# Gate and up products of a two-model fp32 chain: every second pair as a two by two block product with seven block products

## The chip, the cores and the metric

The kernel runs on one core of one Trainium2 chip. The metric is the device time of one execution in microseconds. It computes in fp32 by splitting each operand in a high and a low part of type fp32r and multiplying three times (high by high, high by low, low by high), so one 128 x 128 block of weights costs three matmuls.

## The reference, cut to what matters

Two models run one after the other on x of 512 tokens by 1024 features: two layers with a feed-forward, a mixer and a second feed-forward, and then two layers with a mixer and a convolutional feed-forward. All six feed-forwards have the inner width 2816 and the same shape of work:

```python
x = x + 0.5 * _swiglu(_rms_norm(x, norm_ffn1[l]), ffn1_w_gate[l], ffn1_w_up[l], ffn1_w_down[l])

def conv_ffn(h, w_up, conv_w, conv_b, w_down):
    T = h.shape[1]
    a, b = jnp.split(h @ w_up, 2, axis=-1)
    a_pad = jnp.pad(a, ((0, 0), (CONV_WIDTH_2 - 1, 0), (0, 0)))
    a = sum(a_pad[:, j:j + T] * conv_w[j] for j in range(CONV_WIDTH_2)) + conv_b
    return (jax.nn.silu(a) * b) @ w_down
```

`_swiglu` is silu(h @ gate) * (h @ up) @ down. Each norm divides a token by the root of the mean square of its features; the kernel multiplies by the gain before a product and by rstd behind it.

## The kernel before, in words

Features lie on the 128 partitions and the 512 tokens along the free axis, so x is 8 chunks of 128 x 512 (`KD` = 8) and the inner width is 22 chunks (`KF` = 22). `Core.chain` (L338) runs a list of products one after another: `gated` (gate and up of 22 pairs), `residual` (down, w_out, a_out, b_out: 8 tiles added to x) and `projected` (w_in, a_in, w_kv, w_mem, b_in). There are five chains, with the mixers between them: feed-forward 1, w_in of layer 0; w_out, feed-forward 2 of layer 0, feed-forward 1, w_in of layer 1; w_out, feed-forward 2, a_in, w_mem; a_out, conv feed-forward, w_kv, w_mem, b_in; b_out, conv feed-forward.

All four engines walk through the same list of tiles in one fixed order each, tied by semaphores:

- SP loads a tile of weights into one of four raw slots (L403), once the tile four before is multiplied. In a projected product, behind its load 5, it also loads what the next phase needs (`beside`, L420): masks, and in b_in w_ck and w_cv.
- ScalarE makes the high part of the next tile (`split_hi`, L483), then serves the present one: rstd (L488, L490), Silu (L851 or L853), the high part of the hidden chunk (L855), or in a residual the high part of the next source (L824) and the square (L826).
- VectorE makes the low part of the next tile (`split_lo`, L534), then waits for the present one: in a pair it scales gate and up by rstd (L865, L866), multiplies (L878) and makes the low part (L880), with three tap operations in a conv feed-forward (L871 to L875). In a residual it writes x (L832), multiplies by the next gain (L836), makes the low part of the source (L838) and adds the squares (L844).
- TensorE (L453 to L455) does 8 chunks x 3 matmuls of 512 columns for each part of a pair, 48 in all, or 24 for a tile of 8 chunks, and 22 x 3 for a down tile in two loads of 11 chunks. Behind the first part of a normed product it multiplies the sum of squares by ones (L463).

So VectorE's split of tile u + 1 stands in its program behind all that it does for tile u - 1. w_mem has a source of 256 tokens, and its matmuls 256 columns. The long loops are hardware loops (`repeat`); projected products are written out.

## Time and profile before

| | us |
|---|---|
| median of 3 runs | 3426.49 (3425.42 to 3429.34) |
| span of the profiled execution | 3422.6 |
| TensorE busy | 3326.1 |
| VectorE busy | 1746.2 |
| ScalarE busy | 1271.6 |

The page gives the profiled execution by its span, from the first instruction to the last, and has no separate time for it; the runs' median stands 3.9 us above the span. Busy times are of instructions that overlap, so a busy TensorE need not be at its peak. A wait is put down to the engine whose signal came last.

### The profile page before, as it was taken

How to read it: one execution, taken by the hardware profiler on the slowest of the kernel's cores; microseconds unless marked ns; L12 is line 12 of the kernel's file. 1: busy time of each engine (PE TensorE's matmuls, PEld its weight loads, DVE VectorE, ACT ScalarE, POOL GpSimd, SP SyncE). 2: the span in 40 equal slices, each digit the busy share in tenths (PEclk: the TensorE clock that was granted, in tenths of full speed). 3: DMA queues.
4: the chain of work that ended last, by engine and by line, in shares of the span. 5: the costliest groups of instructions: out<-in, count | busy, mean ns of one | idle time of the engine just before them, and what ended most of it. 6: DMA issues, size and time to landing. Idle time of an engine off the chain costs nothing. (4 is left out here: it accounts for less than half of the span.)

```text
span 3422.6 us, 52494 instructions
## 1 busy us (share of the span) xinstructions
PE 3326.1 (97%) x21166; PEld 2725.5 (80%) x21166; DVE 1746.2 (51%) x2634; ACT 1271.6 (37%) x1871; POOL 334.0 (10%) x277
## 2 busy tenths in 40 slices
PE   7999999899999999999999999989999998899998
PEld 5888879788888888878878888877888876678886
DVE  4444365564443444355474443456665354766652
ACT  3222356742223222245753232335233242643221
POOL 0000224500000000051610000010000001400000
PEclk9999999999999999999999999999999999999999
DMA  3233320033332223231013332322323241023232
GB/s 112 93 97 104 110 80 10 15 102 98 93 106 91 94 96 105 92 104 38 16 62 98 94 104 97 124 68 74 98 94 108 87 138 72 14 93 97 93 109 76
DMA packets 73608, 295.76 MB, mean 86 GB/s; under 512 B 8160, under 2 KB 9056, under 8 KB 72288
## 3 DMA queue, kind: packets, MB, share of 16 engines
q1 hardware_dynamic: 73440, 293.32, 26.1%
q8 instruction: 131, 2.15, 0.3%
q14 instruction: 37, 0.30, 0.0%
HBM read 291.19 MB, written 2.10 MB: 86 GB/s over the span
## 5 line engine op out<-in xcount | busy, mean ns | idle before, releaser
L453 PE MATMUL bank<-src_hi,tile_hi 128*128 128x512 f32 x2736 | 1078.7, 394 | 6.0 <-DVE tile_lo L534 4.7
L455 PE MATMUL bank<-src_hi,tile_lo 128*128 128x512 f32 x2736 | 1065.8, 390 | 0.0
L454 PE MATMUL bank<-src_lo,tile_hi 128*128 128x512 f32 x2736 | 1065.6, 389 | 0.0
L534 DVE TENSOR_TENSOR tile_lo<-raw_tiles,tile_hi 128x1024 fp32r<-128x1024 f32 (+1 forms) x486 | 625.2, 1311 | 75.6 <-ACT tile_hi L483 59.3
L453 PEld LDWEIGHTS bank<-src_hi,tile_hi 128*128 128x128 f32 x2736 | 514.2, 188 | 126.2 <-issue 12.5
L454 PEld LDWEIGHTS bank<-src_lo,tile_hi 128*128 128x128 f32 x2736 | 514.4, 188 | 111.7 <-issue 6.7
L455 PEld LDWEIGHTS bank<-src_hi,tile_lo 128*128 128x128 f32 x2736 | 514.3, 188 | 107.9
L483 ACT ACTIVATE tile_hi<-raw_tiles 128x1024 fp32r<-128x1024 f32 (+1 forms) x486 | 526.1, 1111 | 69.1 <-DMA raw_tiles<-in_b_in 34.3
L453 PE MATMUL bank<-hid_hi,tile_hi 128*128 128x512 f32 x1312 | 510.8, 389 | 0.2
L454 PE MATMUL bank<-hid_lo,tile_hi 128*128 128x512 f32 x1312 | 510.5, 389 | 0.0
L455 PE MATMUL bank<-hid_hi,tile_lo 128*128 128x512 f32 x1312 | 510.4, 389 | 0.0
L453 PEld LDWEIGHTS bank<-hid_hi,tile_hi 128*128 128x128 f32 x1312 | 246.3, 188 | 54.3 <-DVE tile_lo L534 3.5
L455 PEld LDWEIGHTS bank<-hid_hi,tile_lo 128*128 128x128 f32 x1312 | 246.3, 188 | 51.3
L454 PEld LDWEIGHTS bank<-hid_lo,tile_hi 128*128 128x128 f32 x1312 | 246.3, 188 | 51.1
L851 ACT ACTIVATE temps<-temps 128x512 f32<-128x512 f32 x88 | 55.8, 634 | 575.9 <-DVE temps L865 575.9
L865 DVE TENSOR_TENSOR temps<-bank,temps 128x512 f32<-128x512 f32 x88 | 60.8, 691 | 406.1 <-PE bank L455 406.1
L832 DVE SCALAR_TENSOR_TENSOR x_res<-bank,x_res 128x512 f32<-128x512 f32 (+1 forms) x80 | 55.3, 691 | 402.9 <-PE bank L455 402.9
L824 ACT ACTIVATE src_hi<-temps 128x512 fp32r<-128x512 f32 (+1 forms) x72 | 45.6, 634 | 543.3 <-DVE temps L836 543.3
L569 DVE TENSOR_TENSOR big<-bank,hspace 128x512 f32<-128x512 f32 x78 | 54.0, 692 | 201.2 <-PE bank L455 183.7
L880 DVE TENSOR_TENSOR hid_lo<-temps,hid_hi 128x512 f32 (+1 forms) x132 | 91.4, 693 | 120.2 <-ACT hid_hi L855 120.2
L853 ACT ACTIVATE temps<-temps,par 128x512 f32<-128x512 f32 x44 | 31.9, 725 | 288.8 <-DVE temps L875 288.8
L855 ACT ACTIVATE hid_hi<-temps 128x512 f32 (+1 forms) x132 | 83.6, 634 | 121.8 <-DVE temps L878 121.8
(343 smaller groups left out, 3170.7 us busy)
## 6 DMA issues: line engine op xcount, KB each, us to landing
raw_tiles<-in_gu SPq DMA_DIRECT2D x264, 512.0 KB, 3.5
raw_tiles<-in_down SPq DMA_DIRECT2D x96, 704.0 KB, 4.1
raw_tiles<-in_w_in SPq DMA_DIRECT2D x46, 512.0 KB, 3.5
raw_tiles<-in_a_in SPq DMA_DIRECT2D x17, 512.0 KB, 3.5
raw_tiles<-in_w_out SPq DMA_DIRECT2D x16, 512.0 KB, 3.5
raw_tiles<-in_w_mem SPq DMA_DIRECT2D x16, 512.0 KB, 3.5
masks<-in_masks SPq DMA_DIRECT2D x4, 1948.0 KB, 8.1
raw_tiles<-in_b_in SPq DMA_DIRECT2D x9, 512.0 KB, 3.6
```

What stands on the lines that cost most here:

```text
L453: nc.tensor.matmul(bank, wh, hi[:, kk, 0:p.n], start=(kk == 0), stop=False)
L454: nc.tensor.matmul(bank, wh, lo[:, kk, 0:p.n], start=False, stop=False)
L455: mm = nc.tensor.matmul(bank, wl, hi[:, kk, 0:p.n], start=False, stop=last and (p.kind == "gated" or s == p.h - 1))
L483: nc.scalar.activation(self.tile_hi[:, t, 0:kc * P], self.tile_raw[:, t, 0:kc * P], ACT.Copy).then_inc(hi_ready, 1)
L534: v.tensor_tensor(self.tile_lo[:, t, 0:kc * P], self.tile_raw[:, t, 0:kc * P], self.tile_hi[:, t, 0:kc * P].bitcast(F32), ALU.subtract).th ...
L569: v.tensor_tensor(p.dst[:, p.place(i), 0:p.n], p.banks_of(banks, k)[0], self.rstd_of(p), ALU.mult).then_inc(bank_free, 1)
L824: nc.scalar.activation(chunk(self.src_hi, i), self.temps[:, 4 + k % 2, :], ACT.Copy).then_inc(own["next_hi"], 1)
L832: v.scalar_tensor_tensor(chunk(self.x, i), p.banks_of(self.banks, k)[0], float(p.factor), chunk(self.x, i), ALU.mult, ALU.add).then_inc(ow ...
L851: nc.scalar.activation(one, one, ACT.Silu).then_inc(own["activated"], 1)
L855: nc.scalar.activation(chunk(self.hid_hi, i), prod, ACT.Copy).then_inc(own["hid_hi_ready"], 1)
L865: v.tensor_tensor(gate, bank[0], rstd, ALU.mult).then_inc(own["gate_ready"], 1)
L880: v.tensor_tensor(chunk(self.hid_lo, i), prod, chunk(self.hid_hi, i).bitcast(F32), ALU.subtract).then_inc(own["hid_ready"], 1)
```

## The change

Each feed-forward is cut in two halves of 11 pairs: gate and up of the first half, its down product, gate and up of the second, its down product (8 tiles of 11 chunks each). The levelling of the up part by rstd moves behind the down product (`by_rstd`). A pair's gate and up tiles come in one load of 1 MB, laid out as four blocks of 4 chunks. In every second pair (`blocked`; 4 and 6 of the halves of the first feed-forward, 5 and 6 of the others) gate and up, by the two halves of the tokens, are made as a two by two block product with seven products instead of eight. Four sums of weight blocks are formed and split again (`add_weights`, `split_sums_hi`, `split_sums_lo`), and four sums of source blocks (`turn_chunk`), which the five residual products ahead of a first half build with each second tile; in the opening they are built beside the first two pairs. Each block product (`product`) has 4 chunks x 3 matmuls of 256 columns, and partial results are kept by ScalarE (`keep_carried`, `keep_first`, `keep_late`) and added by VectorE. Raw slots fall from four to three, slots of the high parts from four to two, so the high part of a tile now also waits until the tile two before is multiplied. Hardware loops are written out.

```diff
+FIRST_BLOCKED, EARLY_BLOCKED, LATE_BLOCKED = (3, 5, 7, 9), (1, 3, 5, 7, 9), (0, 2, 4, 6, 8, 10)
+def feed_forward(up, down, layer, factor, next_gain, taps=None, tap_bias=None, opens=False):
+    half = KF // 2
+    out = []
+    for part in range(2):
+        blocked = LATE_BLOCKED if part else FIRST_BLOCKED if opens else EARLY_BLOCKED
+        out.append(Product("gated", (up, layer * KF + part * half, KD), half, "x", same_norm=part == 1, blocked=blocked, offset=part * half, taps=taps, tap_bias=tap_bias))
+        out.append(Product("residual", (down, layer * 2 * KD + part, half), KD, "hid", stride=2, factor=factor, by_rstd=True,
+                           next_gain=next_gain if part else None, squared=part == 1))
+    return out
...
-    SLOTS = 4
-    SLOT = 11 * P
+    SLOTS = 3
+    SLOT = 4 * QUARTER
...
-        self.tile_hi = at("tile_hi", [P, self.SLOTS, self.SLOT], self.AT_SPLIT, F32R)
+        self.tile_hi = at("tile_hi", [P, 2, self.SLOT], self.AT_HI, F32R)
...
+                    if u >= prefetched:
+                        if u >= R:
+                            sp.wait_ge(unit_done, u - R + 1)
+                        n = self.SLOT if p.kind == "gated" else kc * P
+                        sp.dma_start(self.tile_raw[:, u % R, 0:n], self.weight_part(name, at, p.stride * p.tile(i))).then_inc(landed[u % R], 16)
...
+                    pe.wait_ge(sum_split, 2 * s + 1)
+                    product(carried, combined, 0, lambda j: turn(j, 3), True, turned=True).then_inc(multiplied, 1)
+                    pe.wait_ge(tile_split, u + 1)
+                    product(first_bank, straight, 0, lambda j: source(j, 0), True, of=0).then_inc(multiplied, 1)
+                    product(single[0], straight, 1, lambda j: source(4 + j, 0), True, of=1).then_inc(multiplied, 1)
+                    pe.wait_ge(kept, 4 * s + 1)
+                    product(carried, combined, 1, lambda j: source(4 + j, 1), False, of=1).then_inc(multiplied, 1)
+                    pe.wait_ge(sum_split, 2 * s + 2)
+                    pe.wait_ge(kept, 4 * s + 2)
+                    product(first_bank, combined, 2, lambda j: turn(j, 0), False, turned=True).then_inc(multiplied, 1)
+                    pe.wait_ge(read_out, 2 * s + 1)
+                    product(single[1], straight, 2, lambda j: turn(j, 2), True, turned=True).then_inc(multiplied, 1)
+                    pe.wait_ge(read_out, 2 * s + 2)
+                    product(first_bank, combined, 3, lambda j: turn(j, 1), False, turned=True).then_inc(unit_done, 1)
...
+                def split_hi(u):
+                    act.wait_ge(landed[u % R], 16 * (u // R + 1))
+                    if u >= 2:
+                        act.wait_ge(unit_done, u - 1)
+                    nc.scalar.activation(self.tile_hi[:, u % 2, 0:width(u)], self.tile_raw[:, u % R, 0:width(u)], ACT.Copy).then_inc(hi_ready, 1)
+                def split_sums_hi(u):
+                    for half in range(2):
+                        act.wait_ge(added_up, 4 * nth(u) + 3 + half)
+                        at = slice(2 * half * QUARTER, 2 * (half + 1) * QUARTER)
+                        nc.scalar.activation(self.sum_hi[:, at], self.sum_raw[:, at], ACT.Copy).then_inc(sum_hi_ready, 1)
...
+                for u, (p, i) in enumerate(units):
+                    if u < last:
+                        split_hi(u + 1)
+                    if p.in_blocks(i):
+                        self.keep_carried(act, own, u, p, i)
+                        if is_pair(u - 1):
+                            self.hidden_hi(act, own, *units[u - 1])
+                        self.keep_first(act, own, u, p, i)
+                        self.keep_late(act, own, u, p, i)
+                    else:
+                        if is_pair(u - 1):
+                            self.hidden_hi(act, own, *units[u - 1])
+                        if in_blocks(u + 1):
+                            split_sums_hi(u + 1)
+                    if i == 0 and p.normed:
+                        rstd_now(p)
+                    if source == "x" and u < 2:
+                        for j in (2 * u, 2 * u + 1):
+                            self.turn_hi_half(act, own, self.open_turns[:, :], j, j)
...
+                for u, (p, i) in enumerate(units):
+                    if is_pair(u - 1):
+                        self.multiply_gate(dve, own, u - 1, *units[u - 1])
+                    if in_blocks(u + 1):
+                        self.add_weights(dve, own, landed[(u + 1) % R], u + 1, *units[u + 1])
+                    if u < last:
+                        split_lo(u + 1)
+                    if is_pair(u - 1):
+                        self.hidden_lo(dve, own, *units[u - 1])
+                    if p.in_blocks(i):
+                        self.first_half(dve, own, u, p, i)
+                        self.scale_gate(dve, own, u, p, i)
+                        continue
+                    if p.kind == "gated":
+                        if source == "x" and u < 2:
+                            for j in (2 * u, 2 * u + 1):
+                                self.open_turn(dve, own, j)
+                        split_sums_lo(u + 1, 0)
+                        split_sums_lo(u + 1, 1)
+                        self.scale_straight(dve, own, u, p, i)
+                        continue
+                    split_sums_lo(u + 1, 0)
+                    if p.kind == "residual":
+                        self.add_residual(dve, own, p, i, u, lambda u=u: split_sums_lo(u + 1, 1))
...
+    def add_weights(self, dve, own, landed, u, p, i):
+        v, s, R = self.nc.vector, self.nth_blocked[p.pairs + i], self.SLOTS
+        added_up = own["added_up"]
+        raw = lambda block: self.tile_raw[:, u % R, block * QUARTER:(block + 1) * QUARTER]
+        total = lambda block: self.sum_raw[:, block * QUARTER:(block + 1) * QUARTER]
+        dve.wait_ge(landed, 16 * (u // R + 1))
+        if s:
+            dve.wait_ge(own["multiplied"], self.before_blocked(s - 1) + 1)
+        v.tensor_tensor(total(0), raw(3), raw(2), ALU.add).then_inc(added_up, 1)
+        if s:
+            dve.wait_ge(own["multiplied"], self.before_blocked(s - 1) + 5)
+        dve.wait_ge(added_up, 4 * s + 1)
+        v.tensor_tensor(total(2), total(0), raw(0), ALU.subtract).then_inc(added_up, 1)
+        dve.wait_ge(added_up, 4 * s + 2)
+        v.tensor_tensor(total(1), raw(1), total(2), ALU.subtract).then_inc(added_up, 1)
+        if s:
+            dve.wait_ge(own["unit_done"], self.unit_blocked[s - 1] + 1)
+        v.tensor_tensor(total(3), raw(0), raw(3), ALU.subtract).then_inc(added_up, 1)
...
+    def keep_carried(self, act, own, u, p, i):
+        n = p.pairs + i
+        s, before = self.nth_blocked[n], self.multiplied_before[n]
+        if n >= 2:
+            act.wait_ge(own["hid_ready"], n - 1)
+        if i < 2 and p.after_turns:
+            act.wait_ge(own["turned"], p.turns + KD // 2)
+        act.wait_ge(own["multiplied"], before + 1)
+        self.nc.scalar.activation(self.kept_halves(n)[1], self.pair_banks(u)[1], ACT.Copy).then_inc(own["kept"], 1)
...
+    def turn_chunk(self, dve, own, early, late, raw, j, n, between=None):
+        v, step = self.nc.vector, own["turn_step"]
+        half = lambda at, k: at[:, k * HALF:(k + 1) * HALF]
+        if n:
+            dve.wait_ge(own["turn_ready"], n)
+        v.tensor_tensor(half(raw, 3), half(early, 1), half(early, 0), ALU.subtract).then_inc(step, 1)
+        v.tensor_tensor(half(raw, 1), half(late, 1), half(early, 1), ALU.subtract)
+        dve.wait_ge(step, 2 * n + 1)
+        v.tensor_tensor(half(raw, 0), half(late, 1), half(raw, 3), ALU.subtract).then_inc(step, 1)
+        dve.wait_ge(step, 2 * n + 2)
+        v.tensor_tensor(half(raw, 2), half(late, 0), half(raw, 0), ALU.subtract).then_inc(own["turned"], 1)
+        if between is not None:
+            between()
+        dve.wait_ge(own["turn_hi_ready"], n + 1)
+        v.tensor_tensor(self.turn_lo[:, j, :], raw, self.turn_hi[:, j, :].bitcast(F32), ALU.subtract).then_inc(own["turn_ready"], 1)
...
+    def add_residual(self, dve, own, p, i, u, between):
+        v, t, bank, levelled = self.nc.vector, p.tile(i), self.banks[u % 2], self.temps[:, 6, :]
+        one, squared = self.x[:, t, :], self.temps[:, 3, :]
+        dve.wait_ge(own["unit_done"], u + 1)
+        if p.by_rstd:
+            if p.added + i:
+                dve.wait_ge(own["x_added"], p.added + i)
+            v.tensor_tensor(levelled, bank[:, :], self.temps[:, 2, :], ALU.mult).then_inc(own["bank_free"], 1)
+            dve.wait_ge(own["bank_free"], self.frees[u])
+            v.scalar_tensor_tensor(one, levelled, float(p.factor), one, ALU.mult, ALU.add).then_inc(own["x_added"], 1)
+        else:
+            v.scalar_tensor_tensor(one, bank[:, :], float(p.factor), one, ALU.mult, ALU.add).then_inc(own["bank_free"], 1)
         if p.next_gain is not None:
+            dve.wait_ge(*self.x_ready(own, p, i, u))
+            fresh = self.temps[:, 4 + i % 2, :]
+            if p.paired_next() and i >= 2:
+                dve.wait_ge(own["turned"], p.turns + i // 2)
+            v.tensor_scalar(fresh, one, p.next_gain[:, t:t + 1], None, ALU.mult).then_inc(own["next_ready"], 1)
+            dve.wait_ge(own["next_hi"], p.fed + i + 1)
+            v.tensor_tensor(self.src_lo[:, t, :], fresh, self.src_hi[:, t, :].bitcast(F32), ALU.subtract).then_inc(own["src_ready"], 1)
+            if p.paired_next() and i % 2:
+                self.turn_chunk(dve, own, self.temps[:, 4, :], fresh, self.turns_raw, i // 2, p.turns + i // 2, between)
+            else:
+                between()
         else:
+            between()
+        if p.squared:
+            dve.wait_ge(own["x_squared"], p.sums + i + 1)
+            if i == 0:
+                v.tensor_copy(self.squares, squared).then_inc(own["sum_done"], 1)
+            else:
+                dve.wait_ge(own["sum_done"], p.sums + i)
+                v.tensor_tensor(self.squares, self.squares, squared, ALU.add).then_inc(own["sum_done"], 1)
```

Not shown: `straight_pair`, which runs a pair as before with gate ahead of up; the additions of kept blocks (`first_half`, `scale_gate`, `multiply_gate`, 256 columns each); memory places, the counting of semaphores, the order of loads and of source chunks in residual tiles (0, 4, 1, 5, ...), and `open_source` and `open_turn`, which make the first source chunk by chunk without look-ahead and then its turned chunks.

## Rows read from the trace of the kernel before

**Rows 1.** The page: TensorE's busy time and its costliest kind of matmul

```profile
PE 3326.1 (97%) x21166; PEld 2725.5 (80%) x21166; DVE 1746.2 (51%) x2634; ACT 1271.6 (37%) x1871; POOL 334.0 (10%) x277
...
L454 PE MATMUL bank<-src_lo,tile_hi 128*128 128x512 f32 x2736 | 1065.6, 389 | 0.0
```

**Rows 2.** The line L865 up to 300 us: duration ns min/median/max, first and last start

```profile
L865 DVE TENSOR_TENSOR temps<-bank,temps x22: 690/692/692, 44.3 to 272.7; 128x512 f32<-128x512 f32 x22
```

**Rows 3.** TensorE's waits by releaser: us in total, times, longest

```profile
PE bank L300 <- ACT temps L315: 13.2, 1, 13.2
PE bank L453 <- DVE tile_lo L534: 13.2, 8, 3.4
```

**Rows 4.** VectorE's timeline in w_out: start us, us, line, [idle before <-releaser]

```profile
704.67 0.69 DVE L832 SCALAR_TENSOR_TENSOR x_res<-bank,x_res 128x512 f32<-128x512 f32 x1 [0.82 <-PE bank L455]
705.40 0.49 DVE L836 TENSOR_SCALAR temps<-x_res,par 128x512 f32<-128x512 f32 x1
706.58 0.69 DVE L838 TENSOR_TENSOR src_lo<-temps,src_hi 128x512 fp32r<-128x512 f32 x1 [0.70 <-ACT src_hi L824]
707.19 0.68 DVE L844 TENSOR_TENSOR temps<-temps 128x512 f32<-128x512 f32 x1
708.05 1.23 DVE L534 TENSOR_TENSOR tile_lo<-raw_tiles,tile_hi 128x1024 fp32r<-128x1024 f32 x1 [0.18 <-ACT tile_hi L483]
710.11 0.69 DVE L832 SCALAR_TENSOR_TENSOR x_res<-bank,x_res 128x512 f32<-128x512 f32 x1 [0.83 <-PE bank L455]
```

**Rows 5.** TensorE's timeline in w_mem: first and 24th matmul of a tile

```profile
2246.33 0.28 PE L453 MATMUL bank<-mem_hi,tile_hi 128*128 128x256 f32 x1
...
2249.09 0.28 PE L455 MATMUL bank<-mem_hi,tile_lo 128*128 128x256 f32 x1
```

**Rows 6.** ScalarE's timeline beside rows 4

```profile
705.92 0.63 ACT L824 ACTIVATE src_hi<-temps 128x512 fp32r<-128x512 f32 x1 [3.33 <-DVE temps L836]
...
706.98 1.04 ACT L483 ACTIVATE tile_hi<-raw_tiles 128x1024 fp32r<-128x1024 f32 x1
```

**Rows 7.** Groups by line and form: count, busy us, mean ns, idle before

```profile
L534 DVE TENSOR_TENSOR tile_lo<-raw_tiles,tile_hi 128x1408 fp32r<-128x1408 f32 x96 | 154.4, 1624 | 34.7 <-ACT tile_hi L483 34.1
...
L873 DVE SCALAR_TENSOR_TENSOR temps<-temps,par 128x512 f32<-128x512 f32 x44 | 33.0, 751 | 6.0 <-DVE temps L871 0.3
...
L810 DVE TENSOR_TENSOR mem_lo<-mem_temps,mem_hi 128x256 fp32r<-128x256 f32 x16 | 6.8, 423 | 1.8 <-ACT mem_hi L799 1.8
...
L483 ACT ACTIVATE tile_hi<-raw_tiles 128x1408 fp32r<-128x1408 f32 x96 | 131.2, 1375 | 19.9 <-DMA raw_tiles<-in_down 19.3
...
L799 ACT ACTIVATE mem_hi<-mem_temps 128x256 fp32r<-128x256 f32 x16 | 6.6, 410 | 32.0 <-DVE mem_temps L793 32.0
```

**Rows 8.** ScalarE's timeline behind a_out: rstd with its table loads

```profile
2385.47 0.69 ACT L488 ACTIVATE temps<-bank,const 128x512 f32<-128x512 f32 x1 [0.31 <-PE bank L463]
2386.18 1.28 ACT L490 ACT_TABLE_LOAD   x1
2387.47 0.63 ACT L490 ACTIVATE temps<-temps 128x512 f32<-128x512 f32 x1
```

**Rows 9.** TensorE's timeline: the first weight matmul

```profile
27.64 0.50 PE L453 MATMUL bank<-src_hi,tile_hi 128*128 128x512 f32 x1 [3.04 <-DVE tile_lo L534]
```

**Rows 10.** DMA issues: count, KB each, median us to landing

```profile
raw_tiles<-in_gu SPq DMA_DIRECT2D x264, 512.0 KB, 3.5
...
x_res<-in_x SPq DMA_DIRECT2D x1, 2048.0 KB, 7.6
```

**Rows 11.** Timelines in b_in: ScalarE at the landing of tile 6, TensorE behind it

```profile
2837.88 1.06 ACT L483 ACTIVATE tile_hi<-raw_tiles 128x1024 fp32r<-128x1024 f32 x1 [16.34 <-DMA raw_tiles<-in_b_in]
...
2840.25 0.50 PE L453 MATMUL bank<-src_hi,tile_hi 128*128 128x512 f32 x1 [1.61 <-DVE tile_lo L534]
```

**Rows 12.** Windows: length, busy PE, PEld, DVE, ACT, POOL, then granted clock, DMA share, GB/s

```profile
27.60:35.00 7.40, 6.06 (x15) 4.48 (x16) 7.20 (x13) 3.79 (x7) 0.00 (x0) 0.61 0.16 66
2835.00:2845.00 10.00, 8.39 (x38) 6.57 (x37) 3.95 (x4) 3.18 (x3) 0.00 (x0) 1.00 0.35 141
```

More of the change, by code:

```diff
@@ L178, in place, with paired_next, tile, in_blocks @@
         return i if self.order is None else self.order[i]
-    def banks_of(self, banks, k):
-        if self.kind == "gated":
-            return [banks[self.bank + 2 * (k % 2) + s][:, 0:self.n] for s in range(2)]
-        return [banks[self.bank + k % 2][:, 0:self.n]]
+    def paired_next(self):
+        return self.kind == "residual" and self.next_gain is not None and self.next.kind == "gated"
+    def tile(self, i):
+        return PAIRED[i] if self.kind == "residual" and self.next_gain is not None and self.paired_next() else i
+    def in_blocks(self, i):
+        return self.kind == "gated" and i in self.blocked
     def makes_beside(self, i):
@@ L433, in _, with sum_of_squares, tile @@
                 self.keep_awake(banks[3], 3)
-                for p in products:
+                def sum_of_squares(p):
+                    if p.source == "mem":
+                        pe.wait_ge(own["made_sum"], KD)
+                    elif p.sums:
+                        pe.wait_ge(sum_done, p.sums)
+                    nc.tensor.matmul(banks[7][:, 0:p.n], self.c("ones", P), self.squares_of(p), start=True, stop=True).then_inc(summed, 1)
+                def tile(u, p, i):
                     hi, lo = self.sources(p.source)
@@ L465, in _ @@
[L465 to L475 removed]
+                    bank = banks[u % 2][:, 0:p.n]
@@ L855, in open_gate @@
[L855 to L863 removed]
+            at = p.offset + i
```

617 lines of the change are left out of this document (343 added, 274 removed).

## The prediction

> **What bounds the kernel now.** The page first: TensorE is busy for 3326 of 3422.6 us [rows 1]. A busy share alone doesn't say that matmuls go at their own pace, so I looked at the spacing of the pairs: the first read of a pair's gate by VectorE (L865) comes 22 times from 44.3 to 272.7 us, so 228.4 / 21 = 10.876 us for a pair of 48 matmuls, 0.2266 us each, one behind the other [rows 2]. The list of waits says the same from the other side: over the whole kernel TensorE waited 13.2 us for split weights (tile_lo), its longest entry beside 13.2 us at the opening [rows 3]. Gated products, down products and w_in are thus bound by TensorE, and whatever takes matmul time out there comes out of the end. But so does anything that now makes TensorE wait. How much room there is for that, the DVE timeline of w_out shows: from one write of x (704.67) to the end of the next split of weights (708.05 + 1.23 = 709.28) VectorE takes 4.61 us of a tile of 24 x 0.2266 = 5.44 us [rows 4].
>
> **Term 1, the products.** 65 of the 132 pairs become blocked (4 + 6 in the first feed-forward, 5 + 6 in each of the other five). Seven products of 4 chunks and 3 matmuls are 84 matmuls of 256 columns in place of 48 of 512. The trace has that shape in w_mem: from 2246.33 to 2249.09 us lie 23 steps, 0.120 us each [rows 5]. That is more than half of 0.2266: both fit about 0.0133 us per matmul beside the columns. A blocked pair takes 84 x 0.120 = 10.08 us and saves 0.796 us; 65 of them save **51.7 us**. The break-even pace would be 10.876 / 84 = 0.1295 us. The Trainium skill (TensorE: Matmul & The Clock Gate, "Back-to-back issue gap") puts a warm isolated gap at N / 2.4 + 2.5 ns, which would be 0.109 and 0.216 us, and would save 1.2 us a pair, 77 us in all; the rows differ from it at both widths, so they decide and the sum takes nothing from the page.
>
> **Does a blocked pair run through?** Prices: a 256-column VectorE operation 0.42 us, a ScalarE copy of it 0.41; 512 columns 0.69 and 0.63; 1024 columns 1.23 and 1.05; 1408 columns 1.62 and 1.38 [rows 4, 6, 7]. By the slopes a 2048-column split is about 2.27 and 1.92 us, a 1536-column one 1.75 and 1.49 (estimates). A dependent operation starts 0.03 to 0.04 us behind the end of the former, an independent one 0.61 us behind the start of a 512 one [rows 4, 6]. Products end at 1.44, 2.88, ... 10.08 us. In a blocked pair ScalarE splits the next tile till 2.1, keeps the first block till 2.5, wanted by the fourth product at 4.3; VectorE ends the 2048-column split at 4.4, hid_lo at 5.0 and reads the third product by 5.4, wanted at 7.2. In the straight pair behind it come 1.3 us of closing, four sums (0 us at their overlap, 2.8 us as a chain), 1.7, 0.6 and twice 1.15 us of splits: done about 8.5 us in, wanted at 10.88. So nothing is late, and these sums cost nothing while that cover stands. With the taps (0.75 us for each of two [rows 7], 0.49 for the third) the copy is ready at 4.0 of 4.3 and the read at 6.85 of 7.2: hidden by 0.3 us. Bounds: 0 to 1 us for each of 22 tap pairs; I take 0. The bank is held no longer, as the next pair has other banks. The levelling by rstd moves from the up half to the down tiles; VectorE has 7.48 us for such a tile and needs about 3.5: 0.
>
> **Term 2, the turns, is the one that decides.** Ahead of five of the six first halves (w_out twice, a_out, b_out, and the down product ahead of layer 1's first feed-forward) each second residual tile also builds a turned chunk: four 256-column operations, a 1024-column copy on ScalarE, a 1024-column subtraction. All of it stands on VectorE ahead of the sum of squares, and so ahead of the split of the tile after next. From the write of x as 0: src_lo starts at 1.91 [rows 4]; four halves from 2.52 to 4.08; the copy to 5.16; the subtraction, whose follower starts at 6.34; squares; split from 6.95 to 8.18. TensorE wants it at 5.24 (a matmul is 0.39 us but its follower starts after 0.23 [rows 1, 2], so x is written 0.2 us after TensorE has gone on). That is 2.95 us late. The even tile behind starts at once and is ready at 12.7 of 13.6, so each odd tile costs once. Tiles 1, 3 and 5: 8.9 us.
> Tile 7 meets the boundary. The first pair's tile is now 2048 columns in one split, ScalarE starting it 2.3 us behind x [rows 6]: 1.0 us late. From tile 7's x as 0, TensorE starts pair 0 at 0.1 and wants the kept block for the fourth product of pair 1 at 0.1 + 10.88 + 0.45 (the sum matmul, an estimate of two steps) + 4.32 = 15.75. The chain to it: squares added at 7.0 in place of 3.2; four weight sums to 9.7; ScalarE's copies of them to 11.05, which stand ahead of rstd; table load, Ln, table load, Exp to 14.95 [rows 8]; levelling 15.7; table load and Silu 16.9; the 2048-column split of pair 2 to 18.7; the kept copy at 19.1. Of these 3.35 us 1.5 show at the sum matmul, which stands in TensorE's queue between gate and up, and 1.85 in pair 1. With 8.9 and 1.0 that is 13.2 us; the taps put three operations less one into that path, 14.9. The down case has 7.48 us tiles: 0.73 more for levelling and 0.39 more for the split make 9.3 against 7.28, three times 2.0, then 2.5 at the sum and 1.85: 10.4. Sum: 2 x 13.2 + 2 x 14.9 + 10.4 = **66.6 us**. Bounds: 0 if the cover were as long as now, 90 if each hand-over cost 0.2 us more.
>
> **Term 3, the opening.** Before, the first matmul waited 3.04 us for tile_lo at 27.64 [rows 9]. Now 1 MB must land: 512 KB take 3.5 and 2048 KB 7.6 us, so about 4.9 [rows 10], and its wide split ends near 31.9. Source chunks lose their look-ahead: 0.49 + 0.63 + 0.69 and two gaps, 1.8 us each, five of them till 40.8; pair 0 ends about 3.4 us later than before. Then four turned chunks with the splits keep VectorE until about 74 us, where blocked pair 3 would start at 69: 5.1, and 0.5 for the copy. **9 us**, bounds 3 and 13.
>
> **Term 4, three slots.** A load is issued one tile later. In b_in the 6 MB beside (w_ck, w_cv, masks) stand in SP's queue behind load 5, and tile 6 landed at 2837.88 with TensorE waiting 1.61 us [rows 11]. They now start 5.44 us later, and tile 6 with them: **5.4 us**; bounds 2 and 7. In w_mem a slot's round (3.5 + 1.06 + 1.22 and gaps, 6.3) exceeds two tiles (5.8): 0.4 us at each third tile, 3 us for 16 tiles with the slower start of the second. In w_in and a_in the split of a tile now also waits until the tile two before is multiplied, as tile_hi has two slots; 2.5 of 5.44 us, hidden, but queued ahead of ScalarE's mixer work: 2 us, bounds 0 and 8.
>
> **Term 5, the clock.** After the 3.04 us of idling and the slow start behind it the granted clock in 27.6 to 35 us averaged 0.61, so part of it at the lower level, 1.2 GHz; around the 1.61 us in b_in it stayed at 1.00 [rows 9, 11, 12]. The new stalls of opening and b_in (5.1, 7.0 us) get about 1.7 us each, and the fifteen odd-tile stalls (2.0 to 2.95 us) 3 us together: **6 us**, bounds 0 and 40 (each falls, 0.39 x 7.4 = 2.9 us).
>
> Nothing moves on POOL. The loops are now unrolled; w_mem is unrolled already and holds 0.120 us, so I take no cost of fetching code.
>
> Sum: -51.7 + 66.6 + 9 + 5.4 + 3 + 2 + 6 = **+40.3 us** on the profiled 3422.6, i.e. 3462.9; the median of the runs stands 3.9 above that span, so **3466.8 us**, 1.2% slower.
>
> **Rivals.**
> *The turns hide (faster).* Place: the split behind an odd tile's add_residual. If it came by 5.24 us instead of 8.18 (chunks built in the 0.8 us that VectorE has free, or shorter hand-overs), term 2 goes and with it half of the clock: 3466.8 - 66.6 - 3 = 3397. For it: VectorE is busy only half the time. Against: its order is fixed and a chain of waits fills the rest. It decides for faster once term 2 is below 26 us. Chance 0.14. With term 2 between 20 and 33 us the result is within 0.2%, about what a measurement of this kernel tells from no change (7 us): 0.06.
> *VectorE becomes the bound with taps.* The 0.3 us of room are an estimate; 1 us late in 22 pairs gives 3489. Chance 0.12.
> *The clock falls at each odd tile.* 15 x 1.7 less the 3 us taken, some 22 more: 3489. The Trainium skill (same page, "HAM oscillation") describes groups of matmuls between waits that all start slow; here the stalls are a fifth of the time, and the one row of 3.04 us had a fall behind it. Chance 0.08.
> *The gain is not there* (products at 0.1295 us or more, as weight loads and matmuls switch halves of banks): 3518; nothing in w_mem speaks for it: 0.04.
> *Forecast:* 0.56.
> Slower 0.80, same 0.06, faster 0.14. The range 3402 to 3494 leaves out the far half of the first rival, the last one, and stacked bounds.
>
> **What would show it.** Matmuls of 128x256 at 0.120 us and blocked pairs of 10.1 us (term 1). In w_out, waits of TensorE for tile_lo of about 2.9 us behind tiles 1, 3 and 5, none behind even ones; at the boundary waits on squares and on ScalarE's kept copy. In b_in one wait near 7 us. I am wrong if w_out keeps its 5.44 us per tile, or if blocked pairs stay above 10.5 us.

## The result and the profile after

The changed kernel takes **3486.74 us** in the median (3481.03 to 3490.54, 4 runs) against 3425.95 us of the kernel before, run beside it (3425.25 to 3429.34, 4 runs): a ratio of 1.0172, with a 95% interval of 1.0158 to 1.0186. It is 1.7% slower. Forecast were +40.3 us and 3466.8 us; measured are +60.8 us (+65.1 between the two profiled spans). The side and the range (3402 to 3494) held; a third of the loss was not foreseen. Each experiment below was run beside the kernel before too, which took 3425.99 to 3428.51 us in the median, so that medians of different experiments compare to within some 3 us; their ratios are to the kernel before.

The page of the changed kernel, its span and busy times:

```profile
span 3487.7 us, 55877 instructions
PE 3320.8 (95%) x23506; PEld 2819.6 (81%) x23506; DVE 2188.5 (63%) x3286; ACT 1475.5 (42%) x2153; POOL 333.9 (10%) x277
L515 PE MATMUL bank<-turn_hi,sum_hi 128*128 128x256 f32 x780 | 221.7, 284 | 4.8 <-issue 4.8
```

Against [rows 1] TensorE's busy time hardly moved (3326 to 3321 us) while the span grew by 65. The blocks did take columns away; the time between them grew, and some of what remained ran slower. TensorE's waits of the changed kernel (us in total, times, longest), to be laid beside [rows 3]:

```profile
PE bank L471 <- DVE tile_lo L622: 56.8, 23, 7.3
...
PE bank L459 <- DVE temps L1066: 8.6, 5, 2.4
...
PE bank L515 <- ACT temps L968: 8.1, 4, 2.9
PE bank L488 <- DVE tile_lo L622: 7.6, 1, 7.6
PE bank L515 <- issue: 4.8, 1, 4.8
```

The first line was 13.2 us before; the two w_mem hold 8.7 us of it now and held 8.6 then. The second is the sum matmul, which waits for the squares; the third is the fourth block product, which waits for ScalarE's kept copy; the last two are the opening. L471 is the first matmul of a tile. Where the rest of its 57 us sits, TensorE's timeline shows for w_out (tiles 2, 4 and 6, each behind an odd tile), the down product ahead of layer 1, and b_in (start us, us, line, idle before and what ended it):

```profile
709.12 0.76 PE L471 MATMUL bank<-hid_hi,tile_hi 128*128 128x512 f32 x1 [2.92 <-DVE tile_lo L622]
...
724.74 0.47 PE L471 MATMUL bank<-hid_hi,tile_hi 128*128 128x512 f32 x1 [2.91 <-DVE tile_lo L622]
...
740.44 0.77 PE L471 MATMUL bank<-hid_hi,tile_hi 128*128 128x512 f32 x1 [2.91 <-DVE tile_lo L622]
...
1085.70 0.46 PE L471 MATMUL bank<-hid_hi,tile_hi 128*128 128x512 f32 x1 [2.00 <-DVE tile_lo L622]
...
2889.03 0.77 PE L471 MATMUL bank<-src_hi,tile_hi 128*128 128x512 f32 x1 [7.25 <-DVE tile_lo L622]
```

VectorE's timeline of one odd tile, from its write of x to the split that TensorE waits for, to be laid beside [rows 4]:

```profile
732.13 0.69 DVE L1045 SCALAR_TENSOR_TENSOR x_res<-bank,x_res 128x512 f32<-128x512 f32 x1 [3.03 <-PE bank L473]
732.85 0.49 DVE L1051 TENSOR_SCALAR temps<-x_res,par 128x512 f32<-128x512 f32 x1
734.04 0.69 DVE L1053 TENSOR_TENSOR src_lo<-temps,src_hi 128x512 fp32r<-128x512 f32 x1 [0.70 <-ACT src_hi L1027]
734.65 0.42 DVE L1009 TENSOR_TENSOR temps<-temps 128x256 f32<-128x256 f32 x1
...
735.77 0.42 DVE L1014 TENSOR_TENSOR temps<-temps 128x256 f32<-128x256 f32 x1
737.33 1.23 DVE L1018 TENSOR_TENSOR turn_lo<-temps,turn_hi 128x1024 fp32r<-128x1024 f32 x1 [1.13 <-ACT turn_hi L988]
738.47 0.69 DVE L1066 TENSOR_TENSOR temps<-temps 128x512 f32<-128x512 f32 x1
739.07 1.22 DVE L622 TENSOR_TENSOR tile_lo<-raw_tiles,tile_hi 128x1024 fp32r<-128x1024 f32 x1
```

From 732.13 to the end of the split at 740.29 are 8.16 us; the prediction built 8.18. Between the end of src_lo and the squares' addition stand the five operations of one turned chunk, 3.8 us, in a tile of 5.44 us that had 0.8 us free.

What the stalls cost beyond their own length is in the windows of the four products w_out, w_out of layer 1, a_out and b_out (from the first to the last write of x; columns as in [rows 12]):

```profile
695.36:749.06 53.70, 44.96 (x169) 35.65 (x168) 34.12 (x50) 18.75 (x24) 0.00 (x0) 0.87 0.27 89
1769.72:1819.42 49.70, 40.47 (x168) 32.05 (x166) 34.04 (x51) 18.77 (x24) 0.00 (x0) 0.97 0.28 96
2369.50:2421.60 52.10, 43.37 (x169) 34.48 (x168) 34.11 (x50) 18.76 (x24) 0.00 (x0) 0.90 0.28 91
3062.23:3112.81 50.58, 41.85 (x169) 33.42 (x168) 34.12 (x50) 18.77 (x24) 0.00 (x0) 0.93 0.28 94
```

And before, the first of them:

```profile
693.79:732.10 38.31, 38.31 (x170) 31.72 (x169) 26.67 (x37) 15.70 (x22) 0.00 (x0) 1.00 0.29 97
```

The same work with the same three stalls takes 49.7 to 53.7 us, and the longer it takes the lower the granted clock is, 0.97 to 0.87: VectorE's busy time is 34.1 us in all four, TensorE's 40.5 to 45.0. Three stalls of 2.92 us on top of 38.3 give 47.1, and with the prediction's 1.0 us for the wide split 48.1; what lies above that is the clock, as e3b_awake_short will show. Right behind the first stall of w_out it was granted at half, the lower of its two levels:

```profile
709.00:711.00 2.00, 1.88 (x5) 1.52 (x6) 1.27 (x3) 0.87 (x2) 0.00 (x0) 0.50 0.06 25
```

Last the blocks themselves: VectorE's first write of x in the down product behind one half and behind the next (opening feed-forward, then a conv one):

```profile
167.68 0.69 DVE L1043 SCALAR_TENSOR_TENSOR x_res<-temps,x_res 128x512 f32<-128x512 f32 x1
...
342.57 0.69 DVE L1043 SCALAR_TENSOR_TENSOR x_res<-temps,x_res 128x512 f32<-128x512 f32 x1
...
2554.18 0.69 DVE L1043 SCALAR_TENSOR_TENSOR x_res<-temps,x_res 128x512 f32<-128x512 f32 x1
...
2730.55 0.69 DVE L1043 SCALAR_TENSOR_TENSOR x_res<-temps,x_res 128x512 f32<-128x512 f32 x1
```

Without taps a half of eleven pairs (six blocked, five straight) and eight down tiles takes 174.89 us. The prediction's terms give 6 x 10.08 + 5 x 10.876 + 8 x 33 x 0.2266 = 174.7. With taps it is 176.37, 1.5 us more (here; 1.1 in the other conv feed-forward).

### The profile page after: what moved, and what is told of

Its sections match the earlier page's. It is cut to its first block and busy times, and to the rows that moved or that the text cites. A ratio compares the mean times of both kernels' runs of the same rounds, so it can differ in the third digit from the quotient of the medians.

```text
span 3487.7 us, 55877 instructions
## 1 busy us (share of the span) xinstructions
PE 3320.8 (95%) x23506; PEld 2819.6 (81%) x23506; DVE 2188.5 (63%) x3286; ACT 1475.5 (42%) x2153; POOL 333.9 (10%) x277
## 5 line engine op out<-in xcount | busy, mean ns | idle before, releaser
L556 ACT ACTIVATE tile_hi<-raw_tiles 128x1024 fp32r<-128x1024 f32 (+3 forms) x354 | 488.9, 1381 | 521.2 <-PE bank L473 424.0
L622 DVE TENSOR_TENSOR tile_lo<-raw_tiles,tile_hi 128x1024 fp32r<-128x1024 f32 (+3 forms) x354 | 582.2, 1645 | 147.1 <-ACT tile_hi L556 138.2
L471 PE MATMUL bank<-hid_hi,tile_hi 128*128 128x512 f32 x1312 | 519.0, 396 | 41.1 <-DVE tile_lo L622 40.9
L488 PE MATMUL bank<-src_hi,tile_hi 128*128 128x512 f32 x1072 | 422.7, 394 | 9.1 <-DVE tile_lo L622 7.6
L489 PE MATMUL bank<-src_lo,tile_hi 128*128 128x512 f32 x1072 | 419.1, 391 | 0.0
L490 PE MATMUL bank<-src_hi,tile_lo 128*128 128x512 f32 x1072 | 418.3, 390 | 0.0
L471 PEld LDWEIGHTS bank<-hid_hi,tile_hi 128*128 128x128 f32 x1312 | 249.7, 190 | 102.4 <-issue 46.8
L471 PE MATMUL bank<-src_hi,tile_hi 128*128 128x512 f32 x624 | 254.2, 407 | 7.3 <-DVE tile_lo L622 7.3
L488 PEld LDWEIGHTS bank<-src_hi,tile_hi 128*128 128x128 f32 x1072 | 202.4, 189 | 53.0 <-DVE tile_lo L622 8.4
L473 PE MATMUL bank<-src_hi,tile_lo 128*128 128x512 f32 x624 | 243.9, 391 | 0.0
L472 PE MATMUL bank<-src_lo,tile_hi 128*128 128x512 f32 x624 | 243.6, 390 | 0.0
L490 PEld LDWEIGHTS bank<-src_hi,tile_lo 128*128 128x128 f32 x1072 | 202.0, 188 | 42.8
L1041 DVE TENSOR_TENSOR temps<-bank,temps 128x512 f32<-128x512 f32 x96 | 66.4, 691 | 271.1 <-PE bank L473 271.1
L489 PEld LDWEIGHTS bank<-src_lo,tile_hi 128*128 128x128 f32 x1072 | 202.5, 189 | 41.3 <-issue 1.7
L515 PE MATMUL bank<-turn_hi,sum_hi 128*128 128x256 f32 x780 | 221.7, 284 | 4.8 <-issue 4.8
L516 PE MATMUL bank<-turn_lo,sum_hi 128*128 128x256 f32 x780 | 221.5, 284 | 0.0
```

The lines of the kernel that those rows point to most:

```text
L471: nc.tensor.matmul(bank, wh, hi[:, c, 0:p.n], start=(c == 0), stop=False)
L472: nc.tensor.matmul(bank, wh, lo[:, c, 0:p.n], start=False, stop=False)
L473: mm = nc.tensor.matmul(bank, wl, hi[:, c, 0:p.n], start=False, stop=(c == p.weights[2] - 1))
L488: nc.tensor.matmul(bank, wh, self.src_hi[:, c, :], start=(k == 0), stop=False)
L489: nc.tensor.matmul(bank, wh, self.src_lo[:, c, :], start=False, stop=False)
L490: mm = nc.tensor.matmul(bank, wl, self.src_hi[:, c, :], start=False, stop=(k == KD - 1))
```

## The experiments

**The turns.** My theory was the prediction's: the blocks give their 50 us and the turned chunks in the residual products take more back. Two runs take one side away each. The first leaves out the turned chunks ahead of five first halves (their products read plain halves of the source, and wait for these instead). It leaves out work that the result needs, and is there for its time alone:

```
-            if p.paired_next() and i % 2:
-                self.turn_chunk(...)
+            if False:
...
-    turn = lambda j, k: (half(self.turn_hi[:, j, :], k), half(self.turn_lo[:, j, :], k))
+    turn = ... if source_x else source(j, k % 2)
```

> Leaves out the turned source chunks ahead of the five first halves (the opening keeps its four); blocked products there read plain source halves in their place, so the output isn't the reference's. Theory (the turned chunks on VectorE's queue make TensorE wait behind odd tiles, at the sum of squares and for the kept block, and the clock falls behind these waits): w_out, a_out and b_out go from about 52 us back to about 39.5 (38.3 before and 1.3 for the wide split of the first pair), the 8.6 us of waits on squares and the 8.1 us on the kept block at the boundaries go, the down product ahead of layer 1 loses 6 us; in all about 70 us less than the changed kernel, 3417 us. Rival (the loss lies in the written-out code, the three slots and the waits inside blocked pairs): no more than 25 us less, 3460 us or more.

Measured: 3411.42 us (3411.14 to 3412.38), 0.9957 of before (0.994 to 0.9973). Its first w_out:

```profile
695.85:734.94 39.09, 38.04 (x168) 31.17 (x166) 26.60 (x35) 15.60 (x21) 0.00 (x0) 1.00 0.39 122
```

All four residual products are at 39.1 us, the waits for squares are gone too, and of those for the kept copy 1.0 us is left. The turns cost 75 us (3486.7 - 3411.4). The profiled executions say the same without the medians: from the first write of x in a residual product that builds turns to the first in the next half's down product, the five stretches together take 914.4 us in the changed kernel and 839.2 here. The second run makes every pair straight and keeps the turned chunks (and adds one wait of VectorE on x_added ahead of the taps):

```
-FIRST_BLOCKED, EARLY_BLOCKED, LATE_BLOCKED = (3, 5, 7, 9), (1, 3, 5, 7, 9), (0, 2, 4, 6, 8, 10)
+FIRST_BLOCKED, EARLY_BLOCKED, LATE_BLOCKED = (), (), ()
```

> Computes all 132 pairs straight, everything else as in the changed kernel (turned chunks too). Theory (a blocked pair saves 0.796 us, less 0.35 us in the 22 with taps and some 13 us of waits of blocked pairs at boundaries and in the opening): about 51.7 - 7.7 - 13 = 31 us more than the changed kernel, 3518 us. Rival (block products give nothing, as the kept copies and sums eat them): within 5 us of 3487. Every pair 10.88 us apart.

Measured: 3512.33 us (3511.63 to 3518.85), 1.0256 (1.0239 to 1.0273). The 65 blocks are worth 25.6 us net of what they bring with them (23.5 between the two profiled spans), somewhat under the 31 expected. The rival that the gain isn't there falls.

**The clock.** Is the time above 48.1 us in those products the clock's? Stand-in matmuls, whose result nobody reads, keep TensorE busy in the stalls:

```
                     tile(u, p, i)
+                    if p.kind == "residual" and p.next_gain is not None and p.paired_next() and i in (2, 4, 6):
+                        for _ in range(7):
+                            nc.tensor.matmul(banks[6][:, 0:384], self.c("ones", P), self.const[:, 0:384], ...)
```

> Seven matmuls of 384 columns on constants behind tiles 2, 4 and 6 of the residual products that build turned chunks, into a bank that nobody reads, in the 2.9 us in which TensorE waits for tile_lo. Theory (each stall lets the granted clock fall in some of the fifteen places, 1.7 us each time): the clock stays at full in these stages, w_out and its like take 48 us in place of 50 to 54, and the kernel about 13 us less, 3474 us. Rival (VectorE's chain sets the period of two tiles, 13.9 us, whatever the clock): no change, 3487 us; or slower, if the added matmuls are themselves late.

Measured: 3494.01 us (3492.74 to 3494.34), 1.0196 (1.0179 to 1.0213); 3474 were expected. A miss by size: seven of them took 4.68 us, longer than the stalls. In the four products with stalls of 2.9 us that came out even, 51.7 us each, the same to 0.02 us where they had scattered over 4, and 206.8 us together against 206.1. The time was lost in the down product, where the stalls are 2.0 us: from its first write of x to its last it took 65.98 us in place of 59.18. The same with four (two in the down product):

```
-                        for _ in range(7):
+                        for _ in range(2 if p.by_rstd else 4):
```

> The changed kernel with stand-in matmuls (128x384, fp32, 0.669 us each in e3_awake) after tiles 2, 4 and 6 of every residual product that feeds a gated one: four of them (2.7 us) in w_out, a_out and b_out, two (1.3 us) in the down product before layer 1's FFN1, so that they stay inside the 2.9 and 2.0 us for which TensorE stands there. Their results are read by no one. Theory (behind a stall TensorE runs on at a low granted clock, and that part of the turns' cost goes if the stall is filled): the four residual stages take about 48 us each instead of 53.7, 49.7, 52.1 and 50.6, with no clock under 0.9 in them, and the kernel 3471 us (3464 to 3477) against 3486.7 for the changed kernel. Rival (the stages' extra time is work of VectorE alone, the clock has no part): 3484 to 3490.

Measured: 3474.68 us (3473.0 to 3480.8), 1.0135 (1.0118 to 1.0151). Its first w_out:

```profile
698.27:746.38 48.11, 46.63 (x192) 35.46 (x190) 34.04 (x51) 18.79 (x24) 0.00 (x0) 1.00 0.31 99
```

All four are at 48.10 to 48.13 us, where the sum above gave 48.1, at a granted clock of 1.00, with VectorE's work unchanged. So 13.6 us of the 206.1 us in the four windows are matmuls at the low clock behind a stall. The medians differ by 12 us; the two profiled spans by only 8.7, as other stretches differ from execution to execution. The down product stayed at 59.18 us. Twelve useless matmuls in a stage make it shorter; the rival with VectorE alone falls.

**b_in and three slots.** Here the 6 MB beside b_in stand in SP's queue between tiles' loads. One load earlier:

```
-                    if i == 5 and p.beside:
+                    if i == (4 if p.arranges else 5) and p.beside:
```

> In b_in the 6 MB beside are issued behind load 4 in place of load 5, as early as in the kernel before. Theory (three slots make the issue one tile later): TensorE's one wait in b_in goes from 7.25 us to about 1.7, the clock doesn't fall there, b_in takes 51 in place of 58.8 us, and the kernel 7 us less, 3480 us. Rival (the wait is of bandwidth and stays whatever the order): no change.

Measured: 3484.7 us (3482.74 to 3487.46), 1.0168 (1.0151 to 1.0185), no difference. TensorE's timeline shows the wait at the tile before:

```profile
2882.93 0.77 PE L471 MATMUL bank<-src_hi,tile_hi 128*128 128x512 f32 x1 [7.56 <-DVE tile_lo L622]
```

The theory missed: whichever tile is queued behind the bytes waits for them. What three slots took away is one tile of cover for it, not the place of the bytes: the kernel before waited 1.61 us [rows 11], and 1.61 + 5.44 = 7.05. So the bytes went behind load 8, the last one (`i == (8 if p.arranges else 5)`):

> The changed kernel with the 6 MB of the mixer's own data (issued beside b_in) put behind load 8 of b_in instead of load 5. Theory (what cost 7.3 us was a tile queued behind those bytes with three slots of weights, and e4_beside only moved it to another tile; this time the bytes stand behind more loads and fall where b_in's remaining tiles are few, or still hit one): if the bytes fit beside the last tiles, b_in takes 51 us instead of 58.8, the kernel 3479 us. Rival (any place in b_in meets one load that must wait for 6 MB; or the mixer behind it then waits for its own data): b_in and mixer together as before, 3484 to 3490, or above if the mixer waits.

Measured: 3477.98 us (3475.34 to 3487.27), 1.015 (1.0128 to 1.0172); 3479 were expected. The wait is gone from the list:

```profile
PE bank L471 <- DVE tile_lo L622: 49.4, 22, 3.4
```

From the last write of x ahead of b_in (in the first conv feed-forward) to the first one of b_out it is 272.1 us in place of 279.3, and 271.1 before the change; the mixer behind did not wait for its data.

**The kept copy in pairs with taps.** In these pairs the fourth product's first weight load comes 0.16 us late, as ScalarE copies only behind its 1.90 us split of the next tile (weight loads, then ScalarE's timeline):

```profile
2652.51 0.19 PEld L515 LDWEIGHTS bank<-src_hi,sum_hi 128*128 128x128 f32 x1 [0.16 <-ACT temps L968]
```

```profile
2650.30 1.90 ACT L556 ACTIVATE tile_hi<-raw_tiles 128x2048 fp32r<-128x2048 f32 x1
2652.10 0.36 ACT L968 ACTIVATE temps<-bank 128x256 f32<-128x256 f32 x1
```

So the copy ahead of the split:

```
-                    if u < last:
-                        split_hi(u + 1)
                     if p.in_blocks(i):
                         self.keep_carried(act, own, u, p, i)
+                    if u < last:
+                        split_hi(u + 1)
```

> The changed kernel with one move: in a blocked pair ScalarE copies the carried product out of its bank before it splits the next tile, not after (the split is 1.9 us). Theory: the wait of the fourth block product for that copy (8.1 us at four boundaries, and 0.35 us in each of the 22 blocked pairs with taps, 7.7 us) mostly goes, and the split that now comes 0.5 us later is hidden: 3474 us (3468 to 3482). Rival (the later split makes the next tile's subtraction late, so that what is saved is paid at the next pair): 3484 to 3495.

Measured: 3492.15 us (3487.29 to 3493.86), 1.0189 (1.0172 to 1.0206): no gain, where 3474 were expected. The wait of the fourth product only took another cause, VectorE's addition of the first half, which stands behind its own 2.3 us split:

```profile
PE bank L515 <- DVE temps L1084: 8.3, 19, 0.8
```

Both engines split the next tile before they serve the present one and were late alike; moving one of them gained nothing.

**A place with room.** A pair of 10.9 us has time for a turned chunk where a tile of 5.4 us has not. So the chunks went into the first four pairs of the product that reads them, made anew from x, one a pair, with the first blocked pair behind them:

```
-FIRST_BLOCKED, EARLY_BLOCKED, ... = (3, 5, 7, 9), (1, 3, 5, 7, 9), ...
+FIRST_BLOCKED, EARLY_BLOCKED, ... = (3, 5, 7, 9), (4, 6, 8, 10), ...
+    def remake_turn(self, dve, own, p, j):
+        for k, c in enumerate((j, KD // 2 + j)):
+            v.tensor_scalar(self.again[:, k, :], self.x[:, c, :], p.gain_before[:, c:c + 1], None, ALU.mult)
+        self.turn_chunk(dve, own, self.again[:, 0, :], self.again[:, 1, :], self.open_turns[:, :], j, p.turns + j)
```

> The changed kernel with the turned chunks taken out of the residual products: VectorE makes each anew from the stream (two multiplications by the gain, 0.5 us each, then the same five steps) in the first four pairs of the gated product that reads them, one a pair, and the blocked pairs of these five first halves are 4, 6, 8 and 10 instead of 1, 3, 5, 7 and 9. The opening stays. Theory (the turns cost 75 us only because a residual tile of 4.7 us has no room for them, while a pair of 20.9 us has): residual stages back at 39 us as in e1_no_turns, 3411 there plus five blocks fewer at 0.8 us gives 3416 us (3408 to 3424), under the kernel before by about 0.3%. Rival (VectorE is full in the pairs with taps too, 2.9+1.0 us more in each of eight of them makes it the bound): 3424 to 3440, with waits of TensorE for tile_lo in the first four pairs of the conv FFNs.

Measured: 3438.63 us (3437.89 to 3443.24), 1.0035 (1.0022 to 1.0048). 48 us of the loss are gone and the residual products are back at 39.1 us, but the theory's 3416 was missed and the rival's 3424 to 3440 came (the 20.9 us that the expectation gives a pair is a slip, a pair takes 10.88). The lost time is mostly at the first blocked pair of the conv feed-forwards (TensorE, then VectorE two pairs earlier):

```profile
2425.42 0.55 PE L519 MATMUL bank<-turn_hi,sum_hi 128*128 128x256 f32 x1 [8.00 <-issue]
```

```profile
2389.49 2.29 DVE L628 TENSOR_TENSOR tile_lo<-raw_tiles,tile_hi 128x2048 fp32r<-128x2048 f32 x1 [1.05 <-ACT tile_hi L560]
...
2395.90 1.23 DVE L1036 TENSOR_TENSOR turn_lo<-open_turns,turn_hi 128x1024 fp32r<-128x1024 f32 x1 [1.13 <-ACT turn_hi L996]
...
2400.68 0.69 DVE L1145 TENSOR_TENSOR temps<-bank,temps 128x512 f32<-128x512 f32 x1 [0.86 <-ACT temps L1087]
2402.42 2.29 DVE L628 TENSOR_TENSOR tile_lo<-raw_tiles,tile_hi 128x2048 fp32r<-128x2048 f32 x1 [1.04 <-ACT tile_hi L560]
```

VectorE goes round in 12.93 us against 10.88 of TensorE, and 3.0 us of that are three waits for ScalarE. The 8.00 us are put down to "issue", but what was late is on VectorE's timeline, the split weight sums behind the last turned chunk (two operations in one row, the first over at about 2425.3):

```profile
2424.11 2.35 DVE L635 TENSOR_TENSOR sum_lo<-sum_raw,sum_hi 128x1024 fp32r<-128x1024 f32 x2
```

If the order and not the work is the bound, work in the waits should clear it: the chunk's first steps behind the taps, its last in the next pair; blocked pairs from 5 on with taps, from 4 on in the opening; the 6 MB as in e6_beside_late:

```
+                        for j in self.turns_split(p, i):
+                            self.turn_chunk_lo(...)
                         self.scale_straight(dve, own, u, p, i)
+                        if p.turns_here and i < KD // 2 and i not in self.turns_split(p, i):
+                            self.remake_turn(dve, own, p, i)
```

> e7_turns_in_pairs showed TensorE standing for 8.0 us ahead of the first blocked pair of both conv FFNs, 4.8 us in the opening, 1.4 to 2.2 us in the others: there VectorE's period with a turn and the taps is 12.9 us against a straight pair of 10.9, of which 3.0 us are waits (1.1 for turn_hi, 0.9 for the gate's activation, 1.0 for tile_hi). Here the turn's first steps stand behind the taps, where they fill two of these waits, and its last step (turn_lo) in the next pair; blocked pairs are 5, 7 and 9 in the first halves with taps, 4, 6, 8 and 10 in the others and in the opening; and the 6 MB stand behind load 8, as in e6_beside_late. Theory (order on VectorE, not its work, made the stalls): the 8.0 us stalls go, 16 of them less 2 x 0.8 for the blocks fewer, 4.8 of the opening, 7 to 8 of b_in: 3438.6 - 14.4 - 4.8 - 7.3 = 3412 us (3406 to 3420), under the kernel before by 0.4%. Rival (VectorE's own work is too much in those pairs): 3424 to 3433.

Measured: 3415.63 us (3414.16 to 3422.23), 0.9963 (0.995 to 0.9977). VectorE's two splits are now 9.91 us apart, with no wait between, and the 8 us stalls are gone, the longest left at a blocked pair being 2.3 us; the time is in the expected range:

```profile
2395.53 2.28 DVE L629 TENSOR_TENSOR tile_lo<-raw_tiles,tile_hi 128x2048 fp32r<-128x2048 f32 x1
...
2405.44 2.29 DVE L629 TENSOR_TENSOR tile_lo<-raw_tiles,tile_hi 128x2048 fp32r<-128x2048 f32 x1
```

The last run puts both engines' share of the kept products ahead of their splits:

```
+                        self.keep_first(act, own, u, p, i)
                     if u < last:
                         split_hi(u + 1)
...
+                    if p.in_blocks(i):
+                        self.first_half(dve, own, u, p, i)
                     if u < last:
                         split_lo(u + 1)
```

> e9_spread, and in a blocked pair ScalarE copies both kept products before it splits the next tile, and VectorE adds the first half before it splits that tile. In e5_keep_first the copy alone came forward, and TensorE's wait of 0.34 us in each blocked pair with taps only changed its cause, from the copy to VectorE's first half, which stands behind the 2.3 us split. Theory: with both ahead that wait goes, 20 times 0.34 us = 7 us, and the copies' wait at the boundaries (some 3 to 8 us): 8 to 14 us under e9_spread. Rival (the splits come later by 2 to 3 us and the next pair waits for its tile_lo): the same as e9_spread or above.

Measured: 3413.76 us (3408.39 to 3418.39), 0.9953 (0.9939 to 0.9967). The wait did go: a conv half takes 175.00 us (first writes of x at 3174.35 and 3349.35) where it was 176.35 in e9_spread. By the same stamps the four conv halves gain 4.0 us together, not the 8 to 14 of the kernel that I expected, since the boundary waits had already gone with the turns (0.3 us of them are left in e9_spread); the medians differ by 1.9 us, which these runs can't tell from none. This version beats both kernels: 12 us under the one before (0.5%), 73 us under the changed one.

## Why the prediction was right, and where its sizes were off

**Term 1, -51.7 us: right.** Halves of the sequence without taps take what 0.120 and 0.2266 us per matmul make of them, 174.9 for 174.7 us.

**A blocked pair runs through: wrong with taps.** I found 0.3 us of room and took 0, with bounds of 0 to 1 us a pair. The room was not there: the copy ended at 2652.46 for a product wanted at 2652.35. Each such pair loses some 0.3 us, inside the bounds: in e1_no_turns, from the first write of x in the residual product to the last of the feed-forward behind it, the two stretches with taps take 394.9 us each and the one behind w_out of layer 1, the same but for the taps, 391.7, so 6.4 us for the 22 pairs. VectorE-bound pairs at 1 us, the second rival, did not come.

**Term 2, 66.6 us: right in mechanism, and near in size.** 2.95 us forecast behind odd tiles, 2.91 to 2.92 measured; 2.0 and 1.99 to 2.00 in the down case. At the sum matmul 1.5 (2.5 in the down case) forecast, 1.17 to 1.68 (2.40) measured. The kept copy was forecast too long: 1.85 us without taps, by the sum 3.55 with them, and 1.85 in the down case; measured 1.15, 2.9 and nothing, 8.1 us for four. The total came out nearer than its parts: the turns cost 75.2 us, of which filling the stalls gave back 12.7 in the same five stretches, so that 62.5 are not the clock of the stalls, and the wide split costs four times 1.2 (TensorE's wait at the first pair behind each of the four products in e1_no_turns), 67.4 in all against 66.6. Of the 62.5 the list has 57.7 as waits (41.0 for tile_lo, 8.6, 8.1). The rest isn't split by any run: a stall costs 0.3 us beyond its listed length even at a clock of 1.00 (below), and at two of the five boundaries the clock of the first 24 to 25 us was 0.93. Such costs, which I had at nothing, made up for a kept copy that I had too long; that much is luck.

**Term 5, 6 us, was the step that failed.** I gave all fifteen odd-tile stalls 3 us of clock together; e3b_awake_short gave back 12.7 to 13.6 at twelve of them (12.7 in the stretches, 13.6 in the windows), and nothing behind the three of the down product. It is not spread evenly. From the start behind one stall to the start behind the next, in w_out and in w_out of layer 1 (columns as above):

```profile
709.12:724.74 15.62, 12.71 (x49) 10.08 (x49) 9.88 (x16) 5.26 (x7) 0.00 (x0) 0.89 0.22 68
724.74:740.44 15.70, 12.79 (x49) 10.08 (x49) 9.87 (x16) 5.26 (x7) 0.00 (x0) 0.87 0.31 102
1783.47:1799.13 15.66, 12.75 (x49) 10.06 (x49) 9.88 (x16) 5.26 (x7) 0.00 (x0) 0.89 0.21 67
1799.13:1813.20 14.07, 11.16 (x48) 8.93 (x49) 9.87 (x16) 5.27 (x7) 0.00 (x0) 1.00 0.35 116
```

Two tiles with one stall should take 2 x 5.44 + 2.92 = 13.8 us. They took 14.1 where the clock stayed at 1.00 (the matmuls behind a stall together start 0.3 us later than at 0.2266 us each) and 15.6 to 15.7 where it fell, so 1.6 us for a fall, near my 1.7. What I had wrong was the number of falls: 3 us are two in fifteen, and the clock fell behind eight of the twelve stalls of 2.9 us (behind the last of b_out only in part). My own rows had a fall behind 3.04 us and none behind 1.61, and 2.9 is near the first. My third rival had a fall behind each, 22 us more; it came about half true. The trace agrees in part with the Trainium skill (TensorE: Matmul & The Clock Gate, "HAM oscillation"), which has groups of matmuls between waits start slow: behind eight of the twelve stalls the clock up to the next wait was 0.81 to 0.90, but behind the other four, with the same wait ahead, it was 1.00. What decides between the two no run here shows.

The mixers, which have waits of their own, took another 7 us in this execution (the four stretches between w_in, w_mem or b_in and the residual product) that no term held. They lose different amounts in different runs (+4.5 us at a_in's mixer after the change, +0.8 in e7_turns_in_pairs), with the clock of the stretch at 0.92 and 0.98; no run was made for this alone, so that it is the clock is argued, not shown.

**Term 3, 9 us: right.** 7.57 us waited for the first tile_lo, then source chunks 1.8 us apart, then 4.79 us at the first blocked pair; up to the first w_in the kernel lost 1.9 us net of the 8.0 us that ten blocks save there, so 9.9.

**Term 4, 10.4 us: near, by misses that offset each other, and nearly all of it in b_in.** That took 7.9 us (5.4 forecast), one wait of 7.25 us; the two w_mem together 0.6 (3 forecast; 25.4 to 26.1 us and 33.4 to 33.2); w_in and a_in 0 (2 forecast), as the wait of ScalarE's split for the multiplied tile stayed hidden.

The sizes, all from the two profiled executions and e1_no_turns: -51.7 + 75.2 for the turns with their clock + 4.9 for the wide split + 6.4 for the taps + 9.9 + 8.5 + 7.4 for the mixers = +60.6, against +65.1 between the two spans; the other 4.5 us I can't name.

## What to carry to other kernels

Fewer matmul columns are worth what the engine saves only if the operations that prepare them stand where the bound engine has a long step: the same five VectorE operations (and two more) cost 75 us in tiles with 0.8 us of room and about 8 us in pairs (the five stretches that take 914.4 us in the changed kernel and 839.2 without turns take 852.5 in e9_spread, and 5.6 of the difference are its seven blocked pairs fewer). When a step is added to a chain of hand-overs, build the chain against the *shortest* unit that it lands in, and if two engines carry the same order, move both. Count a stall at its length and again at what the clock does behind it.

## What the runs showed that was not expected

- Twelve groups of four useless matmuls (and three of two) made the kernel 12 us faster (3474.7 against 3486.7), because behind the stalls that they fill the granted clock otherwise falls to half. Seven in a group, 4.68 us, made it 7 us slower, but not in the stalls of 2.9 us, where what they added and what the clock gave back were even (206.8 against 206.1 us): in those of 2.0 us, behind which the clock had not fallen.
- The same stage with the same stalls took 48.1 to 54.9 us from place to place and run to run (48.09 in e6_beside_late's w_out of layer 1, at a clock of 1.00; 54.90 in that of e2_all_straight, at 0.84), and 48.10 to 48.13 us in all four places once the stalls were filled.
- A wait that the trace puts down to "issue" (4.79 us in the opening, 8.00 us in e7_turns_in_pairs) was a wait on VectorE's sum_lo, the first half of a merged row of two.
